# The gate factor of a gated MLP: token-first from split weights, or channels-first from raw weights

## What was changed

The weights of the gate factor are laid out as column tiles, as those of the first factor are, and are used raw. The gate factor is a float32 product, channels-first, in three PSUM banks in turn, without the token normaliser; nothing of it is split, evicted or transposed. The normaliser is put on the finished down sums, where `h1`, which TensorE now turns on its own and ScalarE copies to SBUF, is added. VectorE splits the low part of all down weights. The down passes of the last four tiles run column half by column half behind the loop, and the final gate product starts with the k-tiles of the first half.

```diff
+GATE_LEAD = 3
+LAST_DOWN = FT - 4
...
-    units += [("U", 0), ("W", 0), ("U", 1), ("W", 1), ("W", 2), ("U", 2), ("W", 3), ("U", 3), ("W", 4)]
+    units += [("U", 0), ("U", 1), ("W", 0), ("W", 1), ("U", 2), ("W", 2), ("U", 3)]
     for i in range(FT):
         units += [("U", i + UP_LEAD)] if i + UP_LEAD < FT else []
+        units += [("W", i + GATE_LEAD)] if i + GATE_LEAD < FT else []
         units += [("D", i + 1)] if EARLY_DOWN <= i + 1 < FT else []
-        units += [("W", i + WB_LEAD)] if i + WB_LEAD < WB_UNITS else []
...
-                eng.wait_ge(s["wb_lo_first"] if n < GROUP else s["wb_lo_ready"], n + 1 if n < GROUP else n + 1 - GROUP)
+                eng.wait_ge(s["whole_used"], WHOLE[unit] + 1)
...
-            for n in range(GROUP, WB_UNITS):
-                pool.wait_ge(s["wb_hi_ready"], n + 1)
-                nc.gpsimd.tensor_tensor(wb_lo[:, n % 2, :], slot(("W", n)), wb_hi[:, n % 2, :].bitcast(F32),
-                                        ALU.subtract).then_inc(s["wb_lo_ready"], 1)
-            for i in range(POOL_DOWN, FT):
-                ...
-                nc.gpsimd.tensor_tensor(lo, slot(("D", i)), hi.bitcast(F32), ALU.subtract).then_inc(s["w_lo_last"], 1)
...
-            for n in range(KT):
-                nc.scalar.activation(u2_hi[:, n, :], u2[:, n, 0:P], ACT.Copy).then_inc(s["u2_hi_ready"], 1)
+            split_high(("D", 0))
+            for half in range(2):
+                act.wait_ge(s["h1_turned"], half + 1)
+                nc.scalar.activation(h2[:, halves(half)], B[half][:, :], ACT.Copy).then_inc(s["h1_kept"], 1)
...
-                if i % GROUP == 0 and i // GROUP < GROUPS - 1:
-                    group_out(i // GROUP)
-                if i + WB_LEAD < WB_UNITS:
-                    up_high(i + WB_LEAD)
...
+            def up_b(i):
+                unit = ("W", i)
+                if i >= 3:
+                    pe.wait_ge(s["g_ready"], i - 2)
+                elif i == 2:
+                    pe.wait_ge(s["R2_ready"], 1)
+                else:
+                    pe.wait_ge(s["h1_ready"], KT)
+                whole(unit, B[B_BANK[i % 3]][:, 0:P], lambda k: u2[:, k, 0:P])
...
-            for i in range(FT):
+            for i in range(LAST_DOWN):
                 if i + UP_LEAD < FT:
                     up_a(i + UP_LEAD)
-                step = i + WB_LEAD
-                if step < WB_UNITS:
-                    up_b(step)
-                down(i)
-                if step == WB_UNITS:
-                    turn_b(GROUPS - 1)
-                elif step < WB_UNITS and step % GROUP == GROUP - 1:
-                    turn_b(step // GROUP)
+                if i + GATE_LEAD < FT:
+                    up_b(i + GATE_LEAD)
+                down(i, 0)
+                down(i, 1)
+            up_b(FT - 1)
+            for half in range(2):
+                for i in range(LAST_DOWN, FT):
+                    if half and i == FT - 1:
+                        turn_h2(0)
+                        turn_h2(1)
+                    down(i, half)
+            gate(0, range(2))
+            gate(1, range(2))
+            gate(2, range(2))
+            turn_h2(2)
+            turn_h2(3)
+            for n in range(len(CHUNKS)):
+                gate(n, range(2, KT // 2))
+            for n in range(len(CHUNKS)):
+                gate(n, range(KT // 2, KT))
...
-                    dve.wait_ge(s["b_turned"], (i - 1) // GROUP + 1)
-                    nc.vector.tensor_tensor(last, B[BT_BANK[(i - 1) // GROUP % 2]][:, at:at + P], last,
+                    dve.wait_ge(s["whole_used"], WHOLE[("W", i - 1)] + 1)
+                    nc.vector.tensor_tensor(last, B[B_BANK[(i - 1) % 3]][:, 0:P], last, ALU.mult).then_inc(s["g_ready"], 1)
...
-                if i < POOL_DOWN:
+                if i < FT:
                     split_low(("D", i))
...
+            def h2_part(n):
+                c = slice(2 * P * n, 2 * P * n + 2 * P)
+                at = 2 * P * (n % 2)
+                dve.wait_ge(s["down_done"], n // 2 + 1)
+                nc.vector.scalar_tensor_tensor(out=h2[:, c], in0=B[n // 2][:, at:at + 2 * P], scalar=col2[:, 0:1], in1=h2[:, c],
+                                               op0=ALU.mult, op1=ALU.add).then_inc(s["h2_ready"], 1)
```

More of the change, by code:

```diff
@@ L89 @@
 SPLIT = {u: i for i, u in enumerate([u for u in UNITS if u[0] in "VKZE"] + [("D", i) for i in range(FT)])}
-WHOLE = {u: i for i, u in enumerate(u for u in UNITS if u[0] in "QAGOU")}
+WHOLE = {u: i for i, u in enumerate(u for u in UNITS if u[0] in "QAGOUW")}
 def trunk_kernel(nc, srcs, vecs_d, masks_d, sink_d, sink_halo_d, pT_d, g_final_d, out_d):
@@ L119, in trunk_kernel @@
             k_own = sb(scope, "k_own", [P, HH, P])
-        with ExitStack() as scope:
-            u2_lo = sb(scope, "u2_lo", [P, KT, P], F32R)
         pad_fk = sb(ctx, "pad_fk", [P, KT, P])
@@ L125, in trunk_kernel @@
             yT = sb(scope, "yT", [P, KT, OH])
-        with ExitStack() as scope:
-            u2_hi = sb(scope, "u2_hi", [P, KT, P], F32R)
         pad_y = sb(ctx, "pad_y", [P, KT, OH])
@@ L143, in trunk_kernel @@
             v_tok = sb(scope, "v_tok", [P, NT, HW])
-        with ExitStack() as scope:
-            wb_hi = sb(scope, "wb_hi", [P, 2, UNIT], F32R)
-            wb_lo = sb(scope, "wb_lo", [P, 2, UNIT], F32R)
         with ExitStack() as scope:
@@ L181, in trunk_kernel @@
             u2 = sb(scope, "u2", [P, KT, OH])
[L182 to L186, removed]
+            sq2 = sb(scope, "sq2", [P, KT, OH])
             R2 = sb(scope, "R2", [P, OH])
@@ L256, in trunk_kernel @@
         names = """first_v first_x first_hi first_lo vecs_in masks_in sink_in p_in gain_in setup lb_step lb_exp masks_ready
-            x_kept squared sq_step u_hi u_lo w_hi w_lo w_lo_last early_down_in gate_w_in gate_w_hi gate_w_lo split_used whole_used
+            x_kept squared sq_step u_hi u_lo w_hi w_lo early_down_in gate_w_in gate_w_hi gate_w_lo split_used whole_used
             v_done v_out_act v_out_dve summed rstd_step rstd_in diag_ready spread rstd_ready
@@ L266, in trunk_kernel @@
             p_hi p_lo embed_out h1_ready u2_ready sq2_ready sq2_step h1_summed mean2 rstd2 diag2 spread2 R2_ready
-            a_ready conv_step conv_sig g_ready u2_hi_ready u2_lo_ready wb_hi_ready wb_lo_first wb_lo_ready wb_used
-            b_out b_turned g_hi_ready g_lo_ready down_done
-            h2_act h2_dve h2_squared h2_sum h2_mean h2_rstd u3_turned u3_hi u3_lo gate_done gate_sig ple_ready ple_added
+            a_ready conv_step conv_sig g_ready h1_turned h1_kept g_hi_ready g_lo_ready down_done
+            h2_ready h2_squared h2_sum h2_mean h2_rstd u3_turned u3_hi u3_lo gate_done gate_sig ple_ready ple_added
             fin_squared fin_sum gained fin_mean fin_rstd fin_act fin_dve stored""".split()
@@ L293, in freed @@
                 eng.wait_ge(s["x_kept"], n + 1)
-            elif kind == "W":
-                eng.wait_ge(s["wb_lo_first"] if n < GROUP else s["wb_lo_ready"], n + 1 if n < GROUP else n + 1 - GROUP)
-            elif kind == "D" and n >= POOL_DOWN:
-                eng.wait_ge(s["w_lo_last"], n - POOL_DOWN + 1)
             elif unit in SPLIT:
@@ L317, in parts @@
         def parts(unit):
-            kind, n = unit
-            if kind == "D" and n >= FT - 2:
-                return wb_hi[:, n % 2, :], wb_lo[:, n % 2, :]
             return sp_hi[:, SPLIT[unit] % SPLIT_SLOTS, :], sp_lo[:, SPLIT[unit] % SPLIT_SLOTS, :]
@@ L351, in trunk_kernel @@
         SCORE_BANK = (6, 7, 1, 0)
-        A_BANK, B_BANK, BT_BANK = (3, 6, 7), 4, (5, 2)
+        A_BANK, B_BANK = (3, 6, 7), (4, 5, 2)
         OUT_BANK = (6, 7, 4, 5)
@@ L514, in split_high @@
                 arrived(act, unit)
-                if unit in (("D", FT - 2), ("D", FT - 1)):
-                    act.wait_ge(s["wb_used"], WB_UNITS + unit[1] - FT + 1)
-                elif n >= SPLIT_SLOTS:
+                if n >= SPLIT_SLOTS:
                     act.wait_ge(s["split_used"], n - SPLIT_SLOTS + 1)
@@ L645, in _ @@
             act.dma_start(g_final[:, :], g_final_d.to_broadcast([P, D])).then_inc(s["gain_in"], 16)
[L647 to L652, removed]
             for n in range(KT):
@@ L659, in _ @@
                 nc.scalar.activation(sq2[:, n, :], h1[:, n, :], ACT.Square).then_inc(s["sq2_ready"], 1)
-                if n in (3, 6):
-                    up_high(n // 4)
-            act.wait_ge(s["u2_ready"], KT)
-            for n in range(KT):
-                nc.scalar.activation(u2_hi[:, n, :], u2[:, n, 0:P], ACT.Copy).then_inc(s["u2_hi_ready"], 1)
+            split_high(("D", 0))
+            for half in range(2):
+                act.wait_ge(s["h1_turned"], half + 1)
+                nc.scalar.activation(h2[:, halves(half)], B[half][:, :], ACT.Copy).then_inc(s["h1_kept"], 1)
             def gate_high(n):
@@ L669, in gate_high @@
                 nc.scalar.activation(gt_hi[:, n, :], gt_raw[:, n, :], ACT.Copy).then_inc(s["gate_w_hi"], 1)
[L671 to L686, removed]
```

(139 more changed lines are left out.)

3 lines of the change are left out of this document (removed).

## The program it belongs to

```
h = h + conv_ffn(rmsnorm(h, g_ffn))          # width 2816
gate = sigmoid(rmsnorm(h, g_ple) @ w_ple_gate)
h = h + gate * (p @ w_ple_up)
out = rmsnorm(h, g_final)

conv_ffn(u):  a, b = split(u @ w_up)         # each 2816 wide
              a = causal_dwconv3(a) + conv_b # along the tokens
              return (silu(a) * b) @ w_down
```

## The kernel as it stood

| | us |
|---|---|
| Time, median of 3 (350.62 to 351.51) | 350.97 |
| Span of the profiled execution, slowest core | 346.4 |
| Spans of the eight cores | 341.7 to 346.4 |
| PE busy / PE weight loads | 312.8 / 265.7 |
| DVE busy | 222.1 |
| ACT busy | 143.0 |
| POOL busy | 137.6 |

### One profiled run, no edit

How to read it: one execution, slowest core, us unless ns; L and a number is a source line. 1 busy time by engine, 2 the same in 40 slices (tenths; PEclk the granted TensorE clock), 3 DMA queues, 4 the chain that set the end, 5 groups by cost and what they waited for, 6 DMA issues and landing times.

```text
span 346.4 us, 4888 instructions; the slowest of 8 cores (341.7 to 346.4 us)
## 1 busy us (share of the span) xinstructions
PE 312.8 (90%) x1853; PEld 265.7 (77%) x1853; DVE 222.1 (64%) x368; ACT 143.0 (41%) x254; POOL 137.6 (40%) x108
## 2 busy tenths in 40 slices
PE   5899999899999999999999899889798897966892
PEld 5688889678888998698999798677687675943692
DVE  1694865936536363767123458889888898888533
ACT  4865423104302324082315454565564736333332
POOL 2499905965225140210103134353535344654100
PEclk9999999899999999999899999999999999995698
DMA  7999671040000175753799999639968899200001
GB/s 156 323 331 311 230 251 67 0 123 1 1 2 0 44 222 184 235 182 96 217 274 293 338 348 324 232 112 292 344 249 304 233 326 288 108 0 1 0 2 61
DMA packets 17895, 61.53 MB, mean 178 GB/s; under 512 B 2256, under 2 KB 3024, under 8 KB 17872
## 3 DMA queue, kind: packets, MB, share of 16 engines
q1 hardware_dynamic: 17296, 60.31, 54.0%
q10 hardware_dynamic: 576, 0.91, 1.3%
HBM read 60.69 MB, written 0.52 MB: 177 GB/s over the span
## 4 chain that ended last, share of the span: by engine, by line
PE 54%; DVE 24%; ACT 8%; DMA 5%; issue 5%; POOL 1%; SPq 0%; POOLq 0%; ACTq 0%; DVEq 0%
PE B L853 7%; DVE g_lo L1538 6%; DVE conv L1534 5%; PE B L789 4%; PE B L791 4%; PE B L790 4%; PE B L764 4%; PE B L765 4%; PE B L766 4%; DMA ring<-w_W_in 3%; ACT wb_hi L652 3%; DVE gt_lo L1552 3%; DMA ring<-w_V_in 2%; DVE conv L1542 2%; ACT gt_hi L669 2%
## 5 line engine op out<-in xcount | busy, mean ns | idle before, releaser
L488 POOL TENSOR_TENSOR wb_lo<-ring,wb_hi 128x1024 fp32r<-128x1024 f32 x18 | 42.9, 2384 | 62.1 <-ACT wb_hi L652 62.1
L1078 PEld LDWEIGHTS B<-u,ring 128*128 128x128 f32 x352 | 42.0, 190 | 7.1 <-DVE a_s L1532 5.2
L1078 PE MATMUL B<-u,ring 128*128 128x130 f32 x352 | 43.7, 276 | 4.0 <-DVE a_s L1532 3.3
L1202 DVE TENSOR_TENSOR sp_lo<-ring,sp_hi 128x1024 fp32r<-128x1024 f32 x24 | 32.2, 1354 | 0.0
L519 ACT ACTIVATE sp_hi<-ring 128x1024 fp32r<-128x1024 f32 x27 | 28.1, 1047 | 7.9 <-PE B L791 5.4
L789 PE MATMUL B<-uh,sp_hi 128*128 128x512 f32 (+1 forms) x80 | 31.0, 387 | 0.0
L790 PE MATMUL B<-ul,sp_hi 128*128 128x512 f32 (+1 forms) x80 | 30.3, 379 | 0.0
L791 PE MATMUL B<-uh,sp_lo 128*128 128x512 f32 (+1 forms) x80 | 30.3, 378 | 0.0
L1538 DVE TENSOR_TENSOR g_lo<-silu,g_hi 128x128 fp32r<-128x128 f32 x22 | 23.3, 1057 | 10.4 <-ACT g_hi L692 10.3
L698 ACT ACTIVATE sgm<-conv 128x128 f32<-128x128 f32 x22 | 6.8, 311 | 52.3 <-DVE conv L1545 52.3
L652 ACT ACTIVATE wb_hi<-ring 128x1024 fp32r<-128x1024 f32 x22 | 23.1, 1049 | 7.4 <-PE B L1101 5.7
(11 more groups left out here) (284 smaller groups left out, 730.2 us busy)
## 6 DMA issues: line engine op xcount, KB each, us to landing
ring<-w_U_in SPq DMA_DIRECT2D x22, 512.0 KB, 6.2
ring<-w_W_in SPq DMA_DIRECT2D x22, 512.0 KB, 5.9
ring<-w_D_in SPq DMA_DIRECT2D x18, 512.0 KB, 6.4
ring<-w_O_in SPq DMA_DIRECT2D x8, 512.0 KB, 5.1
gt_raw<-w_T_in SPq DMA_DIRECT2D x8, 512.0 KB, 8.2
ring<-w_x_in SPq DMA_DIRECT2D x7, 512.0 KB, 12.3
ring<-w_Z_in SPq DMA_DIRECT2D x4, 512.0 KB, 11.8
ring<-w_Q_in SPq DMA_DIRECT2D x4, 512.0 KB, 5.3
```

Source lines behind the costliest of these rows:

```text
L488: nc.gpsimd.tensor_tensor(wb_lo[:, n % 2, :], slot(("W", n)), wb_hi[:, n % 2, :].bitcast(F32), ALU.subtract).then_inc(s["wb_lo_ready"], 1)
L1078: mm = nc.tensor.matmul(B[A_BANK[i % 3]][:, 0:OH], slot(unit)[:, P * k:P * k + P], u2[:, k, :], start=(k == 0), stop=(k == KT - 1))
```

## Measured

The edit saved 6.5% of the run time.

| | before | after |
|---|---|---|
| Time, median of 4 | 350.80 us | 328.76 us |
| Ratio after / before, 95% interval | | 0.9346 [0.9283, 0.9409] |
| Span of the profiled execution | 346.4 us | 324.4 us |
| First product of the first factor to the end, eight cores | 153.3 to 158.3 us | 134.0 to 134.5 us |

One of the four executions after took 376.55 us, its cores 0 to 3 at a clock of about 0.80; it is in the median of 328.76 but not in the ratio.

A forecast was written before the change was run, and what follows sets the result against it. DVE set the old pace at 5.56 us a tile; PE would set the new one at 5.0. From 351 us, 10 less in the loop, 11 less in the tail, 2.5 added waits: 332.5; predicted 333 us, 327 to 342.

The forecast's parts named there:

- The loop: 18 tiles of the gated MLP: PE replaces DVE as the pace, 5.0 us a tile against 5.56, 10 us less.
- The tail: From the 18th tile's end to the first final gate product: PE without a stall, 8.4 us for 19.6, 11 less.
- The halved end: Around the final gate product: added waits, half a microsecond ahead and some 2 us behind, 2.5 us in the sum.
- the head: Stretch before the loop: no term in the sum; the 18 tiles were counted from 208.5 us, with no gain before them.
- The feared way to slower: Loop loads: gate weight slots held until PE reads them, 235 GB/s, 6.7 us a tile, 361 us; chance of slower 0.04.

## Looking back

### Why the prediction held, and where it missed

**The main cause.** In the kernel before, GpSimd split the gate weights in subtracts of 128x1024, 2.4 us each. While one ran, a VectorE instruction of 0.3 us beside it took 1.4 to 2.5 us: it was held until GpSimd was done. VectorE, with the holds and the waits they led to, needed 5.56 us a tile and set the pace, where TensorE needed 4.7. This is shown by three runs. With the split cut to 8 columns and all else kept the kernel took 331.1 us against 348.8, a tile 4.70 us, TensorE busy throughout the loop. With a long GpSimd subtract put beside the short split, for which no engine waits, it took 351.9 us against 349.3. And with the same splits done by VectorE, nothing left out, it took 338.5 us against 349.3, although VectorE has more to do. This behaviour is in the Trainium skill, "SBUF — State Buffer", "Who interferes with whom": VectorE and GpSimd share a pair of ports, and a VectorE instruction with two SBUF inputs contends with a GpSimd instruction that reads SBUF. The traces agree: with a GpSimd subtract added to the changed kernel, `silu<-conv,sgm` took 1.98 us beside it, and in the kernel before `a_s<-B,R`, with one input in PSUM, took 0.28 in the middle of a split.

**The loop: right.** The prediction took TensorE's 5.0 us a tile as the new pace, against 5.56, and 10 us less over 18 tiles. Measured: 89.5 / 18 = 4.97 us, so 0.59 x 18 = 10.6 us. It named the mechanism, GpSimd's splits beside long VectorE instructions. A tile with the raw product takes 4.97 us of TensorE where one with the split product took 4.70; it pays because no gate split is left for any engine. With the splits moved to VectorE a tile took 5.37 us, so 7 us over 18 tiles are the larger part of what lies between that kernel (ratio 0.9685) and the changed one (0.9346). With GpSimd's gate splits cut to 8 columns, its down splits on VectorE and the token-first passes kept, the kernel took 325.4 us, no longer than the changed one: it is the split work and its place that cost, not the layout. That kernel leaves most of the low part out, so it is a bound and not a rival to the change.

**The tail: right in kind, 1.3 us off.** The prediction had TensorE work from the 18th tile to the final gate product without a stall, 8.4 us instead of 19.6. It took 9.7 (294.2 to 303.9): TensorE waited 1.3 us (0.9 on the other seven cores) for the low part of the last tile's product, which VectorE makes last. The stall that the prediction put at nothing comes with the halves: with the end put back whole there was none in the down passes. The sum, 11 us less, became 9.9. The clock stayed at 1.00 there; before, it had been 0.76 and 0.64. With GpSimd's down splits moved to VectorE beside the short gate splits, the time fell from 331.1 to 325.4 us, so about 6 us of the old tail were again held VectorE instructions and the lower clock that stood beside TensorE's waits; no run parts the two.

**The halved end: priced nearly right, its worth overlooked.** Predicted were 2.5 us of added waits, half a microsecond ahead of the final gate product and 2 behind it. Measured were 0.2 us ahead, the end behind the last product grew from 6.7 to 8.6 us, and the gate product itself took 11.9 us instead of 11.5. What the prediction did not ask is what the end would be without the halves: with it put back whole the kernel lost about 0.5 us on the cores with a clock of 1.00 in the loop, and 2 us by the median spans of all executions. The 9.9 us of the tail do not come from the halves: in the old kernel with its end whole and VectorE not held, the same stage took 10.9 us against 18.6 with GpSimd's down splits.

**The missed term: the head.** The prediction counted the loop from 208.5 us, where the first group of gate factors is turned back for VectorE, and gave the changed kernel the same start. But its loop began at 204.7. From the first product to the first down pass were 21.2 us or more before and 18.1 after. The three variants of the old kernel without long GpSimd work beside it also have 21.0 to 21.2 on most cores, so it is not GpSimd. TensorE has less to do there. These are that stretch on core 3 of the kernel before and core 2 of the kernel after, TensorE busy all the time in both, and the products with the identity that bring `h1` to the down sums' place, in each:

```profile
188.70:209.90 21.20, 21.20 (x146) 19.14 (x145) 13.48 (x31) 10.19 (x22) 6.50 (x4) 1.00 1.01 345
190.10:208.20 18.10, 18.10 (x163) 17.92 (x161) 11.01 (x33) 7.95 (x15) 1.13 (x2) 1.00 1.00 327
```

```profile
196.58 1.95 PE L1156 MATMUL B<-ident,h 128*128 128x128 f32 x16
...
198.42 1.04 PE L1025 MATMUL B<-ident,h 128*128 128x128 f32 x8
```

From start to start, four gate products (7.2 us) stand where six units in three passes took 8.9, the products on `h1` take 0.9 us instead of 1.7, and a group's transposes (0.4) are gone. That is 2.9 of the 3.1 us. On the slowest core of the kernel before, TensorE also waited 1.4 us here, once for ScalarE and once for GpSimd. ScalarE's copies of the first two gate units, put back into the changed kernel, cost 0.7 us on two of six cores and nothing on the others. The head is most of the distance from the predicted 333 us to the measured 328.8. Between the two profiled executions the account closes: 10.6 us less in the loop, 9.9 in the tail, 3.2 in the head as the prediction counts it (the loop's start, 17.8 us behind the first product and now 14.6), 0.6 before the first product, which the change does not touch, and 2.3 more in the gate product and the end are the 22.0 us between the spans.

**The feared way to slower** was slots held until TensorE has read them, so that loads fall to 235 GB/s. They ran at 285 GB/s and 0.89 of the DMA engines' time. ScalarE did wait for down weights, but TensorE never for a load in the loop.

**What the forecast rests on.** It takes a clock of 1.00 in the loop. On another chip the changed kernel had 0.81 there on all eight cores of the profiled execution and took 343.3 us against 348.8. No run shows why the clock was lower.

### What to carry to other kernels

When a cheap VectorE instruction is long only now and then, lay its end beside the end of GpSimd's instruction: if they coincide, work given to GpSimd is not free, and moving it back to the busier engine can be faster. To price a removal, find the engine that sets the pace next and count its work; a hold that stays within that engine's time costs nothing until that engine runs out of other work. And set the start of a stage by the same event in both kernels, or a shorter prologue is lost from the sum.

### What the runs showed of the hardware

- Which VectorE instructions are held. Beside a GpSimd subtract of two SBUF tiles those that were held had their tile inputs in SBUF: `conv<-a_s,vecs` 1.73 us and `g_lo<-silu,g_hi` 1.58. Beside a subtract of one tile from itself `silu<-conv,sgm` took 1.98. The first of these reads one tile and two columns of constants, so a second tile is not needed. `a_s<-B,R` with one input in PSUM took 0.28 at 248.80 us, in the middle of the subtract at 248.41.
- The holding goes both ways. A GpSimd subtract of one tile from itself took 1.9 us, but 2.65 us where it began at 223.22 while VectorE's split ran until 224.13, as this row of the changed kernel with the added subtract shows:

```profile
222.91 1.22 DVE L1460 TENSOR_TENSOR gt_lo<-gt_raw,gt_hi 128x1024 fp32r<-128x1024 f32 x1
```

- The clock. With the end made whole, TensorE was busy 2.16 of 4.1 us ahead of the gate product, and its passes, 0.23 us apart before, came 0.43 apart soon after, on core 2:

```profile
305.68 0.39 PE L1097 MATMUL B<-gt_hi,ul 128*128 128x512 f32 x1
305.91 0.52 PE L1098 MATMUL B<-gt_lo,uh 128*128 128x512 f32 x1
306.22 0.63 PE L1096 MATMUL B<-gt_hi,uh 128*128 128x512 f32 x1
306.65 0.63 PE L1097 MATMUL B<-gt_hi,ul 128*128 128x512 f32 x1
```

That is the half level, 1.2 GHz instead of 2.4. In the changed kernel a wait of 1.3 us ahead of the last tile's down passes left the clock at 1.00. With the GpSimd subtract added, two cores that waited there 0.9 and 2.0 us, and 0.6 and 2.0, had their next passes 0.43 us apart, and two that waited 2.0 us, and 0.3 and 2.1, kept 0.23. So a short wait of TensorE can cost more than its length, and another may cost nothing more.
